# Loading the small vectors first, and moving the preparation of an S5 mixer from GpSimd to VectorE

**Trace summary.** How to read it: one execution, slowest core, us unless ns; L and a number is a source line. 1 busy time by engine, 2 the same in 40 slices (tenths; PEclk the granted TensorE clock), 3 DMA queues, 4 the chain that set the end, 5 groups by cost and what they waited for, 6 DMA issues and landing times.

```text
span 341.1 us, 4219 instructions; the slowest of 8 cores (331.3 to 341.1 us)
## 1 busy us (share of the span) xinstructions
PE 302.1 (89%) x1280; PEld 147.8 (43%) x1280; DVE 175.6 (51%) x358; ACT 74.0 (22%) x137; POOL 71.1 (21%) x93
## 2 busy tenths in 40 slices
PE   7896949998998299999999999999899999769693
PEld 2332414453642164454574256455553433325362
DVE  0559999999999898907553653702331000000013
ACT  0562413118440042103200001314021110300001
POOL 0265889987200000110111100000000000000000
PEclk9799898999999589999989699999999999967898
DMA  7999994799756999999979989999999999999920
GB/s 205 319 330 344 327 331 125 224 302 358 238 175 225 292 319 273 322 329 332 321 256 272 284 248 267 374 309 363 315 323 329 329 344 312 325 335 341 334 87 31
DMA packets 27919, 97.78 MB, mean 287 GB/s; under 512 B 3109, under 2 KB 4335, under 8 KB 26618
## 3 DMA queue, kind: packets, MB, share of 16 engines
q1 hardware_dynamic: 22176, 81.16, 73.5%
q0 software_dynamic: 3520, 12.85, 11.4%
q10 hardware_dynamic: 2202, 3.51, 3.5%
HBM read 96.72 MB, written 0.26 MB: 284 GB/s over the span
## 4 chain that ended last, share of the span: by engine, by line
PE 54%; DVE 22%; DMA 7%; SPq 5%; issue 5%; POOL 4%; ACT 1%; DVEq 0%; POOLq 0%; ACTq 0%
PE bank L1457 20%; PE bank L1439 13%; DMA slot_rows<-in_w 5%; SPq L536 5%; PE bank L1451 4%; POOL sp L584 3%; PE bank L1409 3%; DMA xT<-in_xT 2%; DVE by L1022 2%; PE bank L1548 2%; PE bank L1571 2%; DVE rsc L1066 2%; DVE slab L1095 2%; PE bank L1638 1%; DVE mod L1095 1%
## 5 line engine op out<-in xcount | busy, mean ns | idle before, releaser
L1457 PE MATMUL bank<-slot_rows,h 128*64 128x512 f32 x224 | 51.4, 598 | 1.1 <-PE bank L1439 1.0
L1439 PE MATMUL bank<-slot_values,h 128*128 128x384 f32 x128 | 44.8, 505 | 0.0
L1095 DVE SCALAR_TENSOR_TENSOR slab_pair<-slab_pair,cfb 128x1024 f32<-128x1024 f32 x24 | 28.3, 1221 | 30.1 <-DMA slab_pair<-in_mod_late 30.1
L1451 PE MATMUL bank<-h,slot 128*128 128x512 f32 x80 | 35.6, 597 | 0.0
L1457 PE MATMUL bank<-slot_rows,a 128*64 128x256 f32 x176 | 27.0, 453 | 7.9 <-DMA slot_rows<-in_w 7.9
L1439 PEld LDWEIGHTS bank<-slot_values,h 128*128 128x128 f32 x128 | 25.0, 199 | 18.3 <-issue 3.9
L1418 PE MATMUL bank<-h,slot 128*128 128x512 f32 x48 | 24.5, 668 | 8.1 <-ACT h L743 8.1
L1457 PEld LDWEIGHTS bank<-slot_rows,h 128*64 128x64 f32 x224 | 16.3, 136 | 31.8 <-issue 31.7
L683 POOL DMA_DIRECT2D slab_pair<-in_mod_late x12 | 8.7, 724 | 96.5 <-DVE slab_pair L1095 87.6
L1457 PEld LDWEIGHTS bank<-slot_rows,a 128*64 128x64 f32 x176 | 15.0, 159 | 19.3 <-issue 15.8
L1451 PEld LDWEIGHTS bank<-h,slot 128*128 128x128 f32 x80 | 14.8, 190 | 18.2 <-issue 18.2
(11 more groups left out here) (264 smaller groups left out, 397.7 us busy)
## 6 DMA issues: line engine op xcount, KB each, us to landing
slot_rows<-in_w SPq DMA_DIRECT2D x54, 512.0 KB, 18.6
slot_rows<-in_w_in SPq DMA_DIRECT2D x24, 512.0 KB, 13.1
slab_pair<-in_mod_late POOLq DMA_DIRECT2D x12, 1024.0 KB, 11.8
mod<-in_mod_first SPq DMA_DIRECT2D x8, 1024.0 KB, 25.3
slot_gate_query<-in_w SPq DMA_DIRECT2D x16, 384.0 KB, 16.3
slab<-in_mod_late SPq DMA_DIRECT2D x8, 512.0 KB, 11.9
slot_rows<-in_up SPq DMA_DIRECT2D x8, 512.0 KB, 9.1
slot_rows<-in_out SPq DMA_DIRECT2D x8, 512.0 KB, 14.2
```

The costliest lines, as they stand in the source:

```text
L1095: return V.scalar_tensor_tensor(out=src, in0=src, scalar=1.0, in1=cfb[:], op0=ALU.mult, op1=ALU.mult, accum_out=modc[:, i:i + 1])
L1439: ins = mm(ps[step_bank(s)][:, 0:MW], h[:, k, i * P:(i + 1) * P], unit_view(u)[:, k % VK], start=(k == 0), stop=(k == KB - 1))
L1451: ins = mm(ps[step_bank(s)][0:m, :], unit_view(u)[:, k], h[:, k], start=(k == 0), stop=(k == KB - 1))
L1457: ins = mm(ps[bank][TOK * e:TOK * e + TOK, 0:n], tokens, unit_view(u)[:, e, c0:c0 + n], start=first, stop=last)
```

**Starting point.**

- span of the eight cores: 331.3 to 341.1 us
- TensorE matmul busy: 302.1 us (89%)
- VectorE, ScalarE, GpSimd busy: 175.6, 74.0, 71.1 us
- moved by DMA: 97.78 MB, mean 287 GB/s
- first x block squared, last modulation pair summed: 9.30 us, 48.6 us
- GpSimd: coefficients, last two normalisations: 33.39 to 49.16 us, 49.13 to 51.66 us
- GpSimd: angle table, in two parts: 51.62 to 64.44 us, 73.92 to 80.09 us
- TensorE: end of the third window step: 60.8 us
- VectorE: B blocks, C powers: 49.33 to 70.3 us, 70.24 to 85.9 us
- TensorE: `s5_y`: 117.28 to 125.3 us

**Task.**

```python
def _rmsnorm(x, g): ...            # x * rsqrt(mean(x*x) + eps) * g

def _mixer(h, w_in, b_in, ...):
    z = h @ w_in + b_in
    (s5_u, m_qk, m_v, m_o, m_i, m_f, f_q, f_k, f_v, f_f, gates) = _split_in(z)
    y_s5 = _s5(s5_u, s5_a_re, s5_a_im, s5_log_dt, s5_b_re, s5_b_im, s5_c_re, s5_c_im, s5_d, s5_w_glu) @ w_up_s5
    y_m = _mlstm(m_qk, m_v, m_o, m_i, m_f, ...) @ w_up_mlstm
    y_f = _fox(f_q, f_k, f_v, f_f) @ w_up_fox
    g_s5, g_m, g_f = jnp.split(jax.nn.sigmoid(gates), N_BRANCHES, axis=-1)
    merged = g_s5 * y_s5 + g_m * y_m + g_f * y_f
    return merged @ w_out

def reference(x, c, mod_w, mod_b, ...):
    cf = jax.nn.silu(c)
    for l in range(DEPTH):
        mod = cf @ mod_w[l] + mod_b[l]
        sh1, sc1, g1, sh2, sc2, g2 = [m[:, None, :] for m in jnp.split(mod, 6, axis=-1)]
        h = _rmsnorm(x, norm1_g[l]) * (1.0 + sc1) + sh1
        x = x + g1 * _mixer(h, ...)
        h = _rmsnorm(x, norm2_g[l]) * (1.0 + sc2) + sh2
        x = x + g2 * ((jax.nn.silu(h @ ffn_w1[l]) * (h @ ffn_w3[l])) @ ffn_w2[l])
    return _rmsnorm(x, final_g)
```

**Change tried.** SyncE loads the vectors and the row c ahead of x (ScalarE did it in parallel before), and x comes in four pieces instead of two. TensorE spreads c over the partitions ahead of the squares, between two groups of two warming products. VectorE normalises all eight blocks of x (GpSimd had the odd ones), makes the coefficients after the last modulation pair, adds the first eight late slabs ahead of the angle table, and makes that table itself. On TensorE the transposes of B, the chunk inputs, the lag kernels and the output product of S5 come one or two steps of the window later; the chunk inputs come ahead of the lag kernels, which now use banks 4 and 5 and so wait for the first rotation.

```diff
--- before.py
+++ after.py
@@ -122,7 +122,8 @@
     if _u not in DONE:
         DONE[_u] = len(DONE) + 1
 
-WARMING = 4
+WARMING = 2
+XPIECES = 4
 H2_PARTS = [0, 1, 4]
 REWARMING = 8
 
@@ -343,7 +344,7 @@
         s_mask = sem("window_masks_loaded")
         s_mixw = sem("mixer_weights_loaded")
         s_mfb = sem("output_gate_query_bias_loaded")
-        s_x = [sem(f"x_loaded{i}") for i in range(2)]
+        s_x = [sem(f"x_loaded{i}") for i in range(XPIECES)]
         loaded = [sem(f"slot_loaded{i}") for i in range(len(SLOT_KIB))]
         s_pair = [sem(f"slab_pair_loaded{i}") for i in range(len(PAIR_KIB))]
         s_mod0 = loaded[STAGE_FIRST[S5_STAGE]:]
@@ -485,7 +483,7 @@
 
         Y_BANK = (5, 6)
         VIN_BANK = ((4, 5), (6, 7))
-        LAG_BANK = (6, 7)
+        LAG_BANK = (4, 5)
         BT_BANK = (4, 5, 6, 7)
         FOX_BANK = (4, 5, 7)
         UP_BANK, UP_LAST_BANK = (2, 3), (4, 0)
@@ -498,8 +496,11 @@
 
         @block.sync
         def _(sy):
-            for i in range(2):
-                sy.dma_start(xT[:, 4 * i:4 * i + 4, :], t_in["xT"][:, 4 * i:4 * i + 4, :]).then_inc(s_x[i], 16)
+            sy.dma_start(vec[:], t_in["vec"]).then_inc(s_vec, 16)
+            sy.dma_start(crow[:], t_in["c"]).then_inc(s_crow, 16)
+            for i in range(XPIECES):
+                blocks = slice(i * KB // XPIECES, (i + 1) * KB // XPIECES)
+                sy.dma_start(xT[:, blocks, :], t_in["xT"][:, blocks, :]).then_inc(s_x[i], 16)
             def halves(w, r0, c0, n):
                 return w[r0:r0 + P, c0:c0 + 2 * n].rearrange("p (e n) -> p e n", e=2)
 
@@ -614,45 +615,6 @@
             G.tensor_tensor(c_(M4), c_(M4), c_(M4), ALU.mult).then_inc(s_mag, 1)
 
 
-            def normalise(k):
-                G.tensor_tensor(xT[:, k], xT[:, k], rbs[:], ALU.mult).then_inc(s_xn[1], 1)
-
-            pool.wait_ge(s_rbs, 1)
-            normalise(1)
-            normalise(3)
-
-            are, aim = vec[:, V_ARE:V_ARE + 8], vec[:, V_AIM:V_AIM + 8]
-            pool.wait_ge(s_parts, 1)
-            pool.wait_ge(s_trig, 2)
-            pool.wait_ge(s_mag, 1)
...
-            normalise(5)
-            normalise(7)
-
-
-            pool.wait_ge(s_ones, 2)
-            positions = tpos[:].unsqueeze(1).broadcast_to([P, NS5, P])
-            tt(tab_c[:], positions, bcast(c_(THP), P), ALU.mult)
-            ts(tab_c[:], tab_c[:], MAGIC, MAGIC, ALU.add, ALU.subtract)
-            tt(tab_s[:], positions, bcast(th_hi_r[:].bitcast(F32), P), ALU.mult)
-            tt(tab_c[:], tab_s[:], tab_c[:], ALU.subtract)
-            tt(tab_s[:], positions, bcast(c_(TLO), P), ALU.mult)
             G.memset(hkr[:], 0.0)
 
 
@@ -666,9 +628,6 @@
             for j in range(CH // 2, CH):
                 for b in range(4):
                     pool.dma_start(u4[32 * j:32 * j + 32, b::4, :], uj[32 * b:32 * b + 32, :, j, :]).then_inc(s_u4[1], 16)
-
-            tt(tab_c[:], tab_s[:], tab_c[:], ALU.add)
-            G.tensor_scalar(tab_c[:], tab_c[:], -0.5, 0.5, ALU.max, ALU.min).then_inc(s_ang, 1)
 
             for i in range(3):
                 pool.wait_ge(s_ev, STEPS.index(("mqk", i)) + 1)
@@ -712,19 +671,14 @@
                 act.wait_ge(act_step, steps[0])
 
 
-            act.dma_start(vec[:], t_in["vec"]).then_inc(s_vec, 16)
-            act.dma_start(crow[:], t_in["c"]).then_inc(s_crow, 16)
-
-
+            act.wait_ge(s_cb, 2)
+            for half in range(2):
+                A(cfb[:, half * HALF:half * HALF + HALF], ps[1 + half][:], ACT.Silu).then_inc(s_cf, 1)
             for k in range(KB):
-                act.wait_ge(s_x[k // 4], 16)
+                act.wait_ge(s_x[k * XPIECES // KB], 16)
                 if k >= 2:
                     act.wait_ge(s_sqm, k - 1)
                 A(sqx[:, k % 2], xT[:, k], ACT.Square).then_inc(s_sqx, 1)
-                if k == KB // 2 + 1:
-                    act.wait_ge(s_cb, 2)
-                    for half in range(2):
-                        A(cfb[:, half * HALF:half * HALF + HALF], ps[1 + half][:], ACT.Silu).then_inc(s_cf, 1)
             A(xown[:], xT[:, :, OWN], ACT.Copy)
             act.wait_ge(s_scal, 1)
             A(sp[:, SN], sp[:, TH], ACT.Sin).then_inc(s_trig, 1)
@@ -739,7 +693,7 @@
                 A(modc[:, k:k + 1], modc[:, k:k + 1], ACT.Identity, bias=vec[:, V_MOD + k:V_MOD + k + 1])
                 link(A(gs1[:, k:k + 1], modc[:, KB + k:KB + k + 1], ACT.Identity, scale=vec[:, V_N1 + k:V_N1 + k + 1],
                        bias=bias1[:, k:k + 1]))
-                act.wait_ge(s_xn[k % 2], k // 2 + 1)
+                act.wait_ge(s_xn, k + 1)
                 A(h[:, k], xT[:, k], ACT.Identity, bias=modc[:, k:k + 1], scale=gs1[:, k:k + 1]).then_inc(s_h, 1)
                 if k == 0:
                     act.dma_start(bsrc[:], t_in["bsrc"]).then_inc(s_s5w, 16)
@@ -817,11 +771,11 @@
             link(A(tab_c[:], tab_c[:], ACT.Abs))
             A(tab_c[:], tab_c[:], ACT.Sin, bias=halfpi[:, 0:1], scale=-TURN).then_inc(s_tab, 1)
             evac(4)
+
+            act.wait_ge(s_slabd, NFIRST_SLABS)
+            evac(5)
             place_lags(0)
             place_lags(1)
-
-            act.wait_ge(s_slabd, NFIRST_SLABS)
-            evac(5)
 
             act.wait_ge(s_ev, STEPS.index(("f", 0)) + 1)
             link(A(lf[:], fz[0:10, :], ACT.Abs))
@@ -833,8 +787,7 @@
             act.dma_start(bv[:], t_in["bv"]).then_inc(s_mixw, 16)
             act.dma_start(ng[:], t_in["ng"]).then_inc(s_mixw, 16)
 
-            act.wait_ge(s_xn[0], KB // 2)
-            act.wait_ge(s_xn[1], KB // 2)
+            act.wait_ge(s_xn, KB)
             act.dma_start(gates[:], t_in["gate_bias"]).then_inc(s_gbias, 16)
             conv_tanh(0)
             act.wait_ge(s_mfo, 1)
@@ -1011,7 +964,7 @@
                 tt(c_(T1), are, are, ALU.mult)
                 tt(c_(T2), aim, aim, ALU.mult)
                 tt(c_(DEN), c_(T1), c_(T2), ALU.add)
-                V.reciprocal(c_(DEN), c_(DEN)).then_inc(s_parts, 1)
+                link(V.reciprocal(c_(DEN), c_(DEN)))
 
             def per_state(n, w):
                 return bcast(c_(n), w)
@@ -1101,22 +1054,49 @@
                 for v in range(2):
                     mod_column(KB * v + k, mod1[:, k, v]).then_inc(s_modp, 1)
 
-            dve.wait_ge(s_vec, 16)
+            def coefficients():
+                dve.wait_ge(s_trig, 2)
+                dve.wait_ge(s_mag, 1)
+                tt(c_(T1), c_(SH), c_(SH), ALU.mult)
+                ts(c_(CM1), c_(T1), -2.0, None, ALU.mult)
+                tt(c_(T1), c_(MAG), c_(CM1), ALU.mult)
+                tt(c_(PP), c_(EM1), c_(T1), ALU.add)
+                tt(c_(QQ), c_(MAG), c_(SN), ALU.mult)
+                tt(c_(T1), c_(PP), are, ALU.mult)
+                tt(c_(T2), c_(QQ), aim, ALU.mult)
+                tt(c_(CR), c_(T1), c_(T2), ALU.add)
+                tt(c_(CR), c_(CR), c_(DEN), ALU.mult)
+                tt(c_(T1), c_(QQ), are, ALU.mult)
+                tt(c_(T2), c_(PP), aim, ALU.mult)
+                tt(c_(CI), c_(T1), c_(T2), ALU.subtract)
+                tt(c_(CI), c_(CI), c_(DEN), ALU.mult)
+                ts(c_(NCI), c_(CI), -1.0, None, ALU.mult)
+                ts(c_(NAI), c_(QQ), -1.0, None, ALU.mult)
+                ts(c_(AR), c_(PP), 1.0, None, ALU.add)
+
+            def angle_table():
+                dve.wait_ge(s_ones, 2)
+                positions = tpos[:].unsqueeze(1).broadcast_to([P, NS5, P])
+                tt(tab_c[:], positions, bcast(c_(THP), P), ALU.mult)
+                ts(tab_c[:], tab_c[:], MAGIC, MAGIC, ALU.add, ALU.subtract)
+                tt(tab_s[:], positions, bcast(th_hi_r[:].bitcast(F32), P), ALU.mult)
+                tt(tab_c[:], tab_s[:], tab_c[:], ALU.subtract)
+                tt(tab_s[:], positions, bcast(c_(TLO), P), ALU.mult)
+                tt(tab_c[:], tab_s[:], tab_c[:], ALU.add)
+                V.tensor_scalar(tab_c[:], tab_c[:], -0.5, 0.5, ALU.max, ALU.min).then_inc(s_ang, 1)
+
             link(V.tensor_scalar(bias1[:], vec[:, V_MOD + KB:V_MOD + 2 * KB], 1.0, None, ALU.add))
             link(V.tensor_tensor(bias1[:], bias1[:], vec[:, V_N1:V_N1 + KB], ALU.mult))
+            denominators()
             dve.wait_ge(s_cf, 2)
             mod_pair(0)
             dve.wait_ge(s_std, 1)
-            V.reciprocal(rbs[:], rbs[:]).then_inc(s_rbs, 1)
-            dve.wait_ge(s_rbs, 1)
-
-            for k in range(0, KB, 2):
-                V.tensor_tensor(xT[:, k], xT[:, k], rbs[:], ALU.mult).then_inc(s_xn[0], 1)
-                for pair in (k + 1, k + 2):
-                    if pair < KB:
-                        mod_pair(pair)
-                    if pair == 1:
-                        denominators()
+            link(V.reciprocal(rbs[:], rbs[:]))
+
+            for k in range(KB):
+                V.tensor_tensor(xT[:, k], xT[:, k], rbs[:], ALU.mult).then_inc(s_xn, 1)
+                if k + 1 < KB:
+                    mod_pair(k + 1)
 
             def add_slab(q):
                 g, k = divmod(q, KB)
@@ -1198,11 +1178,13 @@
```

(46 more changed lines are left out.)

**After the run.** The edit cost 3.1% of the run time.

The changed kernel took 353.89 us (median of four runs, 352.77 to 355.02) against 345.06 us on record for the kernel before. The ratio of that first comparison is 1.031, with a 95% interval from 1.016 to 1.046. A fourth run of the kernel before, in the same comparison, took 361.68 us, and its third had taken 363.07; the median of all four is 353.37 us, no more than 0.2% from the changed kernel. The ratio rests on the two at 342.9 and 345.06 us, and these are not its usual time. Later, in turn with each other on one chip, six runs of the changed kernel took 350.52 to 352.17 us (median 351.92) and eleven of the kernel before 338.7 to 361.61 us (median 359.79): a ratio of the medians of 0.978, with no interval worked out. The cause is seen in the cores, so spans are told here with the mean granted clock of TensorE beside them.

What follows compares the result with a forecast made beforehand. The prediction took the weight stream as the bound, its twelve late buffers released by the S5 output product. Earlier VectorE work would end that product 13 us sooner, near 112 us: 343 - 13 = 330 us, range 323 to 339.

Steps and rivals of the forecast that it cites:

- The start of the reciprocal 6 us earlier, at about 17.6 us: Early normalisation: with vectors and c loaded first, the reciprocal, at 23.6 us before, starts some 6 us earlier.
- The modulation pass 21 us, its end near 42 us: VectorE's early work: seven modulation pairs (2.3 us each) and eight normalisations (0.6 us), ending near 42 instead of 48.6 us.
- The sum: VectorE's forecast work up to the S5 states, including modulation, coefficients, B blocks, C powers and angle table: states at about 104 us.
- First pass of TensorE over h near 47, from 60.8: TensorE's first pass no longer waits for GpSimd's last h block; most of the 8.1 us wait for h goes.
- B blocks about 9 us instead of 21: VectorE's B blocks, slowed beside GpSimd before, should take about 9 us instead of 21.
- S5 states at 104 us, and with them the product: VectorE's chain delivers the S5 states, which the output product needs, at about 104 us instead of 116.7.
- TensorE there at the same time, its wait of 8.0 us down to 0 to 3, and no half clock behind it: TensorE, one window step further, reaches the S5 product as the states come; the wait shrinks and the half clock after goes.
- Product end near 112, and everything after it a fixed 216 us: The S5 output product ends near 112 instead of 125 us, 13 us earlier; the last 216 us follow from it.
- The base, 343 us: The time of the kernel before, from which the forecast took 13 us to reach 330.
- The strongest way to the other side: Weight queue idle from 92 us, VectorE late for the lag product's wait; product ends at 122 or later, time 341 us.
- No change: Whole kernel's time within 2% of the kernel before, chance 0.17.

**Why the prediction was wrong.**

The prediction was 330 us with a range of 323 to 339 and a chance of 0.78 of faster; the measured time was 353.89. Cores are of two kinds here: at full clock (mean 0.92 and above) and low (0.81 for most of the span, mean 0.90 and below).

**The main cause: the S5 output product, which releases the twelve late weight buffers, did not come earlier, because the work that VectorE took over used up what it had saved, and its start could not be moved as far as forecast.** Between core 6 of the profile before and core 0 of the profile after, VectorE ended the last modulation pair 1.6 us earlier and saved 9.8 us in the B blocks and 4.5 in the C powers, and it spent 4.4 us on the coefficients (47.6 to 52.0), 8.0 us on the angle table (75.9 to 83.9) and 3.2 us more on the eight slabs. It released the product at 117.1 us, where it had released it at 116.7. The forecast had this at 104. With the early part alone (loads first, VectorE normalising all blocks, coefficients and angle table left on GpSimd) the product started at a median of 112.2 us over eight cores, and cores at full clock ended at a median of 330.3 us. With the whole change it started at 117.4 and they ended at 339.0; before, at 117.5 and 336.0. With five of the seven table operations left out of the whole change the product started at 111.4, and the low cores ended 6.5 us earlier, at a median of 341.9 against 348.4. Whether full cores lose 3 us by the whole change is not shown: the 22 that were seen all come from the first comparison, and there the eight full cores of the profile before had a median of 338.1 us.

The second cause lies in the metric. In the profiled execution after the change the two cores at full clock ended at 339.4 and 339.6 us, and the slowest, at the low clock, at 351.2. Of the 24 us between forecast and measurement about 13 are the product that did not move, and about 11 the cores at the low clock.

Step by step:

- *The start of the reciprocal 6 us earlier, at about 17.6 us.* Wrong. It was 22.6 to 23.4 us on five cores of the profile and 20.1 to 20.2 on three, where the kernel before has 21.2 to 24.2. c was there early, but TensorE spreads it ahead of the squares now, between two groups of warming products, and on core 0 all of these ran at 0.94 us each where a product takes 0.44 us at speed; the first square was multiplied at 12.38 us, and in the kernel before at 10.07. On the three cores these products were at speed and the first square came at 10.1.
- *The modulation pass 21 us, its end near 42 us.* This is the step that failed by most. The sum counted VectorE's work and left out that the weights of the pass have to land. The 21 us were right on core 0 (26.7 to 47.7). On the three cores that began 3 us earlier the pass ended no earlier for it, at 47.0 to 47.6, for VectorE waited for weights in it: on core 1 three times, 2.2 us in all, and the last pair could start only at 44.14 us. The DMA share was 0.99 from 23 to 50 us on core 0, so these loads had no room. With the coefficients behind the pass, the B blocks began at 52.05 us and not at 46.5.
- *First pass of TensorE over h near 47, from 60.8.* 51.6 us. A gain of 9 us, of the 14 forecast; the 8.1 us wait for h fell to 1.0.
- *B blocks about 9 us instead of 21.* 11.2 us (52.05 to 63.3), two operations still being slow beside GpSimd's masking of u. In SBUF — State Buffer, section Who interferes with whom, the Trainium skill says that a VectorE operation with two inputs from SBUF and a GpSimd operation that reads SBUF block each other by turns; the trace agrees, with 0.28 us for one operation alone and 1.61 us beside GpSimd.
- *The eight slabs.* The sum left them at what they had taken, 9.5 us; ahead of the angle table they took 12.6 (63.3 to 75.9), one of them 3.36 us and one 2.28 where 1.22 is the time of one alone, both beside GpSimd's masking of the keys.
- *S5 states at 104 us, and with them the product.* The states came at 114.8 us, the product was released at 117.1. The sum was short by 5.6 (start of the B blocks), 2.2 (B blocks), 3.2 (slabs) and about 2 in smaller terms, 0.5 each in C powers and table among them. The lag diagonal (2.2 us) is not one of them: it stood ahead of the product before too, from 104.5 to 106.7 us, and only changed places with the second states.
- *TensorE there at the same time, its wait of 8.0 us down to 0 to 3, and no half clock behind it.* TensorE arrived at 111.5 us and waited 6.0 us, on all sixteen cores seen, and on core 0 the clock was 0.50 from 117 to 123 us, as it had been before.
- *Product end near 112, and everything after it a fixed 216 us.* The product ended at 125.8 us. The second half held only roughly: on cores at full clock, product to end took 209.1 to 216.3 us before (twelve cores), 213.6 and 215.4 after, and 208.7 to 211.3 with the early part alone (six cores). So part of what the early part gained came behind the product, and what brought it is open.
- *The base, 343 us.* Wrong as a base. It is the time of executions in which all eight cores keep their clock, and the kernel before did that in 3 of the 35 executions whose cores are on record. In the other 32 between two and eight cores had the low clock and set the time, 353 to 366 us; the changed kernel had such cores in all 12. The metric is the slowest core, so the typical time of both kernels is that of a low core, and the first comparison set two of the rare times of one kernel against the usual ones of the other. That the profile in hand showed one of the rare ones was bad luck.
- *The strongest way to the other side*, that VectorE is late by 14 us of added work, the product ends at 122 us or later and the time is 341 us, had the right mechanism and nearly the right span for undisturbed cores. The weight stream did slacken, with a DMA share of 0.74 from 110 to 130 us against 0.95 before. But the added work was 12.4 us, and the wait was at the product (6.0 us) and not, as it said, at the lag product ahead of it (0.5 us). No change had been given a chance of 0.17, too small, and the low cores were not in it.

At the low clock the change does bring something. There the stream of weights is not the bound for most of the time: on a core at 0.81 in the kernel before TensorE was busy 40.00 of 40 us from 200 to 240 us while the DMA share was 0.82. So what counts is how far TensorE has come. In the kernel before a low core fell to 0.81 at 60 us and began the last window step of the keys (fk 2) at 137.0 us; in the changed one it fell at 130 us and began that step at 126.0 us. Over all executions low cores ended at a median of 355.2 us before and 348.4 after (353.4 and 347.5 in the later comparison, on one chip in turn), and the medians of the kernels in turn were 359.79 and 351.92 us, 2.2% less. The single parts tell where this comes from. With the later order of TensorE's S5 work alone low cores ended at 348.7 us against 355.8 beside them, and with the early part alone at 353.3 against 353.4, though there too the clock fell only at 125 us. In the profiles low cores end earlier the earlier TensorE begins the first window step of the values: at 148.0 us in the kernel before (they end at 355.7), 141.7 with the early part alone (353.7), 134.6 with the order alone (347.6), 135.7 and 136.5 with the whole change (347.2 and 349.6), 129.0 with the table's arithmetic left out (342.6); these are medians over the low cores of one execution each, on more than one chip. So the gain on low cores is that of TensorE's lead, as far as four executions of the order alone can show it. A gap of 5 us put back into the changed kernel took the lead away again (144.1 us), and the kernel took 357.5 us. What was shown is that the low clock is met by either kernel; whether the change makes it more frequent (12 of 12 executions against 32 of 35) these numbers can't tell.

**What to carry to other kernels.**

Before a kernel's time is forecast from one profile, look at the clock of every core in several executions: the metric may be set by cores that the profile in hand does not show, and they may have another bound (here TensorE's own work instead of the weight stream). When an engine is relieved of waiting for a helper by doing the helper's work itself, add up its whole chain to the point that releases the critical buffers, and set beside each stretch when its data land; here 12.4 us of moved work and 3.2 us lost in the slabs used up the 14.3 us saved in the B blocks and the C powers, and the pass at the start could not end before its last weights were there at 44 us. A lead on an engine that waits at the next join is worth nothing there, but it is worth something when that engine becomes the bound: one window step, 9 us, was worth 7 us on low cores.

**What the runs showed of the hardware.**

- A third level of TensorE's clock, 0.81 of full speed, beside 1.00 and 0.50: the sixteen products of one window step took 8.69 us at it and 7.13 at 1.00. In the profiles all affected cores of an execution fell to it within 3 us of each other: at 59 to 60 us in the kernel before and 61 to 64 with the gap put in, where TensorE had stood still until 51 to 55 us; at 128 to 130 after the change and 125 with the early part alone, where it had stood still for 6 to 8 us ahead of the S5 product; but also at 128 to 131 with the order alone and 121 to 123 without the table's arithmetic, where it had waited there for 2.2 us at most, and on one core not at all. Early work alone did not bring it: on core 0 of the changed kernel TensorE was busy 25.55 of 27 us from 23 to 50 us at a clock of 1.00, and on none of the eight did the 0.81 come before 128 us.
- The 0.81 ended at 284 to 304 us on all low cores of the profiles but two, and on core 4 of the changed kernel TensorE was busy 40.00 of 40 us from 280 to 320; no wait goes ahead of the rise. On two cores of the kernel before it ended at about 222 us, after a stretch at 0.50.
- In TensorE: Matmul & The Clock Gate, Part 1, Seeing it yourself, the Trainium skill describes a peak-current limiter that sets a whole die to 13/16 of the clock, 81%, under dense matmuls on several of its cores. The level agrees with the 0.81 here.
- A low core of the kernel before ended 19 us later than a full one (median 355.2 against 336.0 us), and one of the changed kernel 11 us later (349.6 against 339.0 in the first comparison, which alone had both). How many other cores were low made no difference to a full core: in the kernel before full cores ended at medians of 336.2, 336.1, 335.4 and 335.9 us with none, two, four and six cores low.
